# One block for all stages of a hybrid decoder layer, with another order at the first attention units and of the last loads

## The chip, the cores and the metric

The kernel runs on the 8 cores of one Trainium2 chip. Every core works on its own 256 of the 2048 tokens; nothing is exchanged between cores. The metric is the device time in microseconds of the slowest core. Engines are named as the profile names them: PE (TensorE, with its weight loads as PEld), DVE (VectorE), ACT (ScalarE), POOL (GpSimd) and SP (SyncE, which issues the loads).

## The reference, cut to what matters

```python
def _layer(x, mem, w_in, w_a2, b_a, gla_nw, w_mkv, w_out, ln_g, ln_b):
    proj = x @ w_in                                     # (2048,1024) @ (1024,3088)
    gq, gk, gv, gg, ga, sq, sk, sv, sg, mq, mg = _split_cols(proj)
    log_a = log_sigmoid(ga @ w_a2 + b_a) / 16
    o_gla = rmsnorm_per_head(_gla(gq, gk, gv, log_a)) * gla_nw   # gated linear attention
    o_sb  = _stick_breaking(sq, sk, sv)                 # 4 heads of 64
    o_mem = _mem_attn(mq, mem, w_mkv)                   # softmax over 256 memory tokens
    mix = concat(o_gla * silu(gg), o_sb * silu(sg), o_mem * silu(mg))
    return _layer_norm(ALPHA * x + mix @ w_out, ln_g, ln_b)

# stick-breaking, strictly causal (s < t):
#   beta[t,s] = sigmoid(q_t . k_s / 8)
#   A[t,s]    = beta[t,s] * prod_{s<j<t} (1 - beta[t,j]);   o_t = sum_s A[t,s] v_s
```

All data is fp32. A product on PE is made of three passes over high and low words (`three_passes`): ACT rounds a tensor to its high word, DVE subtracts to get the low one.

## The kernel before, in words

A core holds 256 own tokens (two tiles of 128) and walks back over up to seven earlier pairs of tiles ("pair j", 256 tokens each). There are four functions, each a stage:

- `project_own`: projections of the own tokens and of the memory, in units `gk, ga, gq, mq, sq, gv0, km, vm, sv, sk` on PE. While the last units run, it also makes the linear attention inside the tile (level banks, DVE's `overlay` into `att`) and the memory attention. `sk` (the own keys) is the last unit, with other PE work in between; its last twelve matmuls are the stage's last.
- `stick_prefix`: stick-breaking attention, in 32 units n = 4 j + h over pairs j and heads h. A unit is: `scores` (PE) into `zs`, `sigmoids` (ACT) into `beta` and `keep`, for pair 0 a causal mask (POOL), `weights` (DVE: a scan over `keep` and a product with `beta` into `prod`), `turn` (four PE transposes into `tb`), `round_wT` (ACT) and `split_wT` (DVE), `weighted_sum` (PE into `ob`). Between these PE runs `products(j+1)`: the 144 matmuls that project keys, values and linear-attention keys (`gla`) of the next pair, a quarter in each unit, half ahead of `turn` and half behind. `split_keys` (DVE) and `round_keys` (ACT) prepare a pair's keys; `split_x` and `round_x` prepare the tokens two pairs ahead, a quarter in each unit, and PE waits for all four quarters at the first unit of the next pair.
- `gla_prefix`: the linear attention's state over the seven earlier pairs (`outer`, matmuls into `mt`), then `s_ps` = `mt` times the value weights `w_gv`. It stands in the same block as `stick_prefix`, so that engines go from one to the other without meeting.
- `finish_own`: state update, RMS norm, output projection with `w_out` (`project`), residual and layer norm.

Every engine runs its instructions in the order in which they are written; waits are on semaphores. A block ends with a meeting of all engines: there is one behind `project_own` (line 91, before L1128) and one behind `gla_prefix` (L1954, before L1847). PSUM banks and buffers are reused between stages, which the meetings make safe. For pair 0 POOL masks all of `beta` and `keep`, 2 x 128x256 each, and DVE and PE work on the full 256 keys of both query tiles. The first quarter of `products(1)`, which is 24 `gla` and 12 key matmuls, runs ahead of the first scores. SP issues the loads of one queue in order; the second load of the value weights `w_gv` comes last, after `nw`, `ln_w` and `ln_c`.

Of the kernel before, what the change touches and what calls it, by code (L numbers as in the profile page):

```python
# [12 lines left out]
P = 128  # L13
# [52 lines left out]
def project_own(nc, ins, ident, later, x_hi, x_lo, x_raw, wk, wvka, q_both, gate, gv, qs, att, kd, end_decay, mem_out, o_sb, state, scratch, units_ps, k_ps):  # L66
# [24 lines left out]
    with ExitStack() as ctx:  # L91
        sb = lambda n, s, d=F32: ctx.enter_context(nc.sbuf_tensor(n, s, d))
        sem = lambda n: ctx.enter_context(nc.semaphore(n))
# [28 lines left out]
        kd_ps = bank[:, 0, 0:W]  # L122
        mo_ps = bank[:, 0, :].rearrange("p (s c) -> p s c", s=TILES)
        lev_ps = lambda b: bank[:, 1 + b % 2, :]
        wide_ps = bank[:, 3:5, :]
# [18 lines left out]
        block = ctx.enter_context(nc.Block())  # L144
# [409 lines left out]
        def _(pe):  # L554
# [118 lines left out]
            def turn_keys():  # L673
# [21 lines left out]
                (3, lambda: memory_output(1)))  # L695


def stick_prefix(nc, ins, x_hi, x_lo, x_raw, wk, wvka, q_both, v_ps, kt_ps, ident, k_all, ga_all, o_sb, gate, w2_raw, w2, low_0, low_t, k_ps, block, sems):
# [13 lines left out]
    with ExitStack() as ctx:  # L712
# [28 lines left out]

        HEAD_ROWS = [(slice(half * DH, (half + 1) * DH), slice(half, None, 2)) for half in range(2)]
        QUARTERS = SB_H

# [45 lines left out]
        def _(sp):  # L790
            for n in range(1, NPRE + NG + 2):

                if RS < n < NPRE + RS:
                    sp.wait_ge(x_split, QUARTERS * (n - RS))
                elif n >= NPRE + RS:
                    sp.wait_ge(gw_split, n - NPRE - RS + 1)
# [39 lines left out]
        def _(act):  # L836
# [7 lines left out]
            def sigmoids(n):  # L844
                act.wait_ge(z_ready, n + 1)
                if n >= SIG:
                    act.wait_ge(w_done, n - SIG + 1)
# [5 lines left out]
            def round_keys(j):  # L853
                if j:
                    act.wait_ge(kt_ready, j)
# [6 lines left out]
            def round_values(j):  # L862
                if j:
                    act.wait_ge(v_ready, j)
# [10 lines left out]
            def round_wT(n):  # L875
                act.wait_ge(w_turned, n + 1)
                if n >= 2:
                    act.wait_ge(av_done, n - 1)
                nc.scalar.activation(wT[0][:, n % 2], tb[:, :].rearrange("p (i t q) -> p i t q", i=2, t=TILES), ACT.Copy  # L879
                                     ).then_inc(wt_rounded, 1)  # L880
# [27 lines left out]

            round_keys(0)
            sigmoids(0)  # L910
            round_values(0)
            sigmoids(1)
            for n in range(NUNIT):
# [5 lines left out]
                if h == 1 and j + 1 < NPAIR:  # L919
# [24 lines left out]
                if (j, h) == (LAST, 1):  # L944
# [4 lines left out]
                    last.then_inc(low_rounded, 1)  # L949
                if j + 2 < NPAIR:  # L950
# [9 lines left out]
        def _(dve):  # L960
# [20 lines left out]
            def weights(n):  # L981
# [9 lines left out]
                if j == 0:  # L991
                    nc.vector.memset(prod[:, s, :, OWN:OWN + 1], 1.0)
# [3 lines left out]
                for t in range(TILES):  # L996
                    k = keep[:, ring, t, :][:, ::-1]
                    last = nc.vector.tensor_tensor_scan(prod[:, s, t, 0:OWN][:, ::-1], k, k,  # L998
# [4 lines left out]
                nc.vector.tensor_tensor(prod[:, s, :, 1:OWN + 1], beta[:, ring], prod[:, s, :, 1:OWN + 1],  # L1003
                                        ALU.mult).then_inc(w_done, 1)

            def split_wT(n):
                dve.wait_ge(wt_rounded, n + 1)
                nc.vector.tensor_tensor(wT[1][:, n % 2], tb[:, :].rearrange("p (i t q) -> p i t q", i=2, t=TILES),  # L1008
                                        wT[0][:, n % 2].bitcast(F32), ALU.subtract).then_inc(wt_done, 1)
# [25 lines left out]

            split_keys(0)
            split_values(0)
            weights(0)
            for n in range(NUNIT):
# [3 lines left out]
                if h == 1 and j + 1 < NPAIR:  # L1043
# [14 lines left out]
                if n == NUNIT - 2:  # L1058
                    split_low(3)
                if j + 2 < NPAIR:  # L1060
# [16 lines left out]
        def _(pe):  # L1077
            def products(j):
# [16 lines left out]
                def gla(i):  # L1095
                    by_token(k_ps[:, 0:HW + RANK], i, slice(HW, VKA), (k_taken, 2 * (j - 1) + i), k_ready)

                if j == 1:
                    gla(0)
                for a in range(2):  # L1100
                    keys(a)
                if j > 1:
                    gla(0)
                for i in range(2):
                    by_token(v_ps[:, i * HW:(i + 1) * HW], i, slice(0, HW), (v_taken, j) if i == 0 else None,
                             v_ready if i else None)
# [40 lines left out]
            def turn(n):  # L1147
# [3 lines left out]
                for i in range(2):  # L1151
                    for t in range(TILES):
# [4 lines left out]
            def weighted_sum(n):  # L1157
# [4 lines left out]
                for i in range(2):  # L1162
                    for part in range(2):

                        last = nc.tensor.matmul(ob[:, h, :], v_both[:, j % 2, i, h, :, :].rearrange("p b d -> p (b d)"),
                                                wT[part][:, n % 2, i].rearrange("p t q -> p (t q)"),
# [20 lines left out]
            AT_START = len(todo := products(1)) // 4  # L1187
            run(todo, 0, AT_START)
            scores(0)
            scores(1)  # L1190
            for n in range(NUNIT):
                j, h = divmod(n, SB_H)
                if j < LAST:
                    todo = products(j + 1)[0 if j else AT_START:]
# [820 lines left out]
```

## Time and profile before

| | |
|---|---|
| median of 3 runs | 383.67 us (383.64 to 385.42) |
| the profiled execution | 383.85 us |
| its span on the slowest core (core 7), first to last instruction | 382.1 us |
| spans of the eight cores | 379.4 to 382.1 us |
| busy share of PE, DVE, ACT, POOL on core 7 | 93%, 73%, 57%, 8% |

The span is 1.75 us shorter than the execution's time, and what is worked out from the trace is added to that. PE is the busiest engine; its ends are modelled and its matmuls overlap, so what it loses is read from idle time and from starts, not from the busy share. A wait is read from the idle time ahead of an instruction, and from the engine that ended it.

### The profile page before, as it was taken

To read this page: it belongs to the slowest core of one execution; us is meant where nothing else is said; L and a number is where in the kernel's file an instruction comes from. 1 tells how busy PE (TensorE), PEld (TensorE's weight loads), DVE (VectorE), ACT (ScalarE), POOL (GpSimd) and SP (SyncE) were. 2 spreads that over 40 slices of the span, in tenths; PEclk is the share of its full clock that TensorE was granted. 3 is DMA by queue.
4 is the path that set the end of the run, shared out by engine and by line. 5 is a ranking of instruction groups with operands and counts; after the bars stand their busy time and mean duration, and the time that the engine had idled before them with its cause. 6 is when DMAs were issued, how large, how long until landed. Compare 5 with 4: busy or idle time off the path is not lost. (4 is left out here: it accounts for less than half of the span.)

```text
span 382.1 us, 7049 instructions; the slowest of 8 cores (379.4 to 382.1 us)
## 1 busy us (share of the span) xinstructions
PE 357.2 (93%) x2828; PEld 348.2 (91%) x2828; DVE 279.5 (73%) x486; ACT 217.5 (57%) x387; POOL 32.4 (8%) x56
## 2 busy tenths in 40 slices
PE   2999999997899999999999999999999999968992
PEld 2999999987899999999999999999999999967881
DVE  3678988866978668677677767967866788376846
ACT  4477798745655454454545546555697787356401
POOL 8600000036300000000000000000100000000002
PEclk9999999999999999999999999999999999989997
DMA  7987850023030030301102030323438699500002
GB/s 213 297 257 245 265 174 3 0 81 153 2 110 3 3 110 2 111 0 38 74 3 111 1 111 2 115 106 111 124 120 307 230 300 306 158 0 2 0 0 110
DMA packets 6961, 41.61 MB, mean 109 GB/s; under 512 B 897, under 2 KB 1170, under 8 KB 2578
## 3 DMA queue, kind: packets, MB, share of 16 engines
q1 hardware_dynamic: 6498, 40.13, 32.0%
q10 hardware_dynamic: 432, 1.05, 0.7%
q8 instruction: 22, 0.36, 0.4%
q14 instruction: 9, 0.07, 0.1%
HBM read 40.13 MB, written 1.05 MB: 108 GB/s over the span
## 5 line engine op out<-in xcount | busy, mean ns | idle before, releaser
L850 ACT ACTIVATE beta<-zs 128x512 f32<-128x512 f32 x32 | 19.2, 601 | 57.8 <-PE zs L1144 55.2
L1008 DVE TENSOR_TENSOR wT_lo<-tb,wT_hi 128x512 fp32r<-128x512 f32 x32 | 22.1, 691 | 32.8 <-ACT wT_hi L879 32.4
L998 DVE TENSOR_TENSOR_SCAN prod<-keep,carry 128x256 f32<-128x256 f32 x56 | 38.9, 736 | 0.0
L879 ACT ACTIVATE wT_hi<-tb 128x512 fp32r<-128x512 f32 x32 | 19.2, 600 | 29.9 <-PE tb L1154 29.7
L1128 PE MATMUL k_ps<-wvka_hi,x_hi 128*128 128x272 f32 x112 | 33.4, 298 | 0.3 <-PEq L91 0.3
L1548 PE MATMUL mt<-kd_hi,x_hi 128*128 128x256 f32 x112 | 31.9, 285 | 0.6 <-DVE kd_lo L1427 0.6
L1128 PE MATMUL k_ps<-wvka_lo,x_hi 128*128 128x272 f32 x112 | 32.4, 289 | 0.0
L1128 PE MATMUL k_ps<-wvka_hi,x_lo 128*128 128x272 f32 x112 | 32.3, 288 | 0.0
L1128 PE MATMUL kt_ps<-x_hi,wk_hi 128*128 128x256 f32 x112 | 32.1, 287 | 0.0
L1128 PE MATMUL v_ps<-wvka_hi,x_hi 128*128 128x256 f32 x112 | 32.0, 286 | 0.0
L1128 PE MATMUL kt_ps<-x_lo,wk_hi 128*128 128x256 f32 x112 | 31.8, 284 | 0.0
L1128 PE MATMUL kt_ps<-x_hi,wk_lo 128*128 128x256 f32 x112 | 31.7, 283 | 0.0
L1128 PE MATMUL v_ps<-wvka_hi,x_lo 128*128 128x256 f32 x112 | 31.7, 283 | 0.0
L1548 PE MATMUL mt<-kd_lo,x_hi 128*128 128x256 f32 x112 | 31.7, 283 | 0.0
L1548 PE MATMUL mt<-kd_hi,x_lo 128*128 128x256 f32 x112 | 31.6, 283 | 0.0
L1128 PE MATMUL v_ps<-wvka_lo,x_hi 128*128 128x256 f32 x112 | 31.4, 281 | 0.0
L1548 PEld LDWEIGHTS mt<-kd_hi,x_hi 128*128 128x128 f32 x112 | 21.4, 191 | 0.9 <-issue 0.9
L1003 DVE TENSOR_TENSOR prod<-beta,prod 128x512 f32<-128x512 f32 x32 | 21.9, 684 | 0.0
L1128 PEld LDWEIGHTS k_ps<-wvka_hi,x_hi 128*128 128x128 f32 x112 | 21.1, 189 | 0.5 <-issue 0.5
L1548 PEld LDWEIGHTS mt<-kd_lo,x_hi 128*128 128x128 f32 x112 | 21.4, 191 | 0.0
L1128 PEld LDWEIGHTS kt_ps<-x_hi,wk_hi 128*128 128x128 f32 x112 | 21.4, 191 | 0.0
L1548 PEld LDWEIGHTS mt<-kd_hi,x_lo 128*128 128x128 f32 x112 | 21.4, 191 | 0.0
(351 smaller groups left out, 1241.5 us busy)
## 6 DMA issues: line engine op xcount, KB each, us to landing
x_raw<-in_xT SPq DMA_DIRECT2D x7, 1024.0 KB, 4.9
x_raw<-in_x_pre SPq DMA_DIRECT2D x7, 1024.0 KB, 6.9
x_raw<-in_w_gate SPq DMA_DIRECT2D x4, 1024.0 KB, 4.8
wo_raw<-in_w_out SPq DMA_DIRECT2D x4, 1024.0 KB, 9.1
x_raw<-in_w_vka SPq DMA_DIRECT2D x2, 1056.0 KB, 7.3
x_raw<-in_x_gk SPq DMA_DIRECT2D x4, 512.0 KB, 6.3
x_raw<-in_w_own SPq DMA_DIRECT2D x2, 1024.0 KB, 6.5
third_raw<-in_w_own SPq DMA_DIRECT2D x2, 512.0 KB, 10.9
```

The lines of the kernel that those rows point to most:

```text
L850: nc.scalar.activation(beta[:, s], z, ACT.Sigmoid, scale=SCALE)
L879: nc.scalar.activation(wT[0][:, n % 2], tb[:, :].rearrange("p (i t q) -> p i t q", i=2, t=TILES), ACT.Copy).then_inc(wt_rounded, 1)
L998: last = nc.vector.tensor_tensor_scan(prod[:, s, t, 0:OWN][:, ::-1], k, k, 1.0 if j == 0 else before[:, t, :], ALU.mult, ALU.bypass)
L1003: nc.vector.tensor_tensor(prod[:, s, :, 1:OWN + 1], beta[:, ring], prod[:, s, :, 1:OWN + 1], ALU.mult).then_inc(w_done, 1)
L1008: nc.vector.tensor_tensor(wT[1][:, n % 2], tb[:, :].rearrange("p (i t q) -> p i t q", i=2, t=TILES), wT[0][:, n % 2].bitcast(F32), ALU.sub ...
L1128: last = nc.tensor.matmul(out, a, b, start=start, stop=stop)
L1548: last = nc.tensor.matmul(mt[:, k, :], x, kd, start=(p == 0 and i == 1 and k % 2 == 0 and n == 0), stop=(p == NPRE - 1 and i == 1 and k % ...
```

## The change

All four stages stand in one block, and the two meetings fall away. In their place each reader of a reused buffer waits for the semaphore of what used it before (`keys_free`, `own[...]`, `prefix[...]`). The PSUM banks of `project_own` are renumbered (the memory scores take banks 0 and 1, the level banks 3 and 4 of its five). Then:

- At the head of `stick_prefix` ACT and DVE take the own values ahead of the own keys, and PE starts `products(1)` with 24 value matmuls in place of the 24 `gla` and 12 key ones.
- In unit 0 PE runs 60 matmuls of `products(1)`, 36 ahead of `turn(0)` and 24 behind it; units 1 to 3 run 20 each. So the keys of pair 1 are complete in unit 0, and `round_keys(1)` and `split_keys(1)` move from unit 1 to the end of unit 0.
- For pair 0 only the diagonal blocks are masked, one 128x2x128 select for `keep` and one for `beta`; tile 0's scan, product, transposes and weighted sum leave out keys 128 to 255, which are masked for it.
- POOL's fills of `k_lo`, `low_0` and `low_t` and SP's loads of pairs 2 and 3 no longer wait for the first meeting, only for their buffers.
- SP issues `w_gv` ahead of `nw`, `ln_w` and `ln_c`.

```diff
-        block = ctx.enter_context(nc.Block())          # project_own's, and finish_own's: both gone
+        def keys_free(engine):
+            engine.wait_ge(own["s_ready"], TILES)
+            engine.wait_ge(own["m_done"], TILES)
+            engine.wait_ge(own["same_done"], 1)
+        def triangles(x):
+            return x.rearrange("p t (i c) -> p (t i) c", c=P)[:, ::TILES + 1, :]
+        def seen(j, t):
+            return OWN if j else (t + 1) * P
...
+            keys_free(pool)
             for (_, heads), (others, _) in zip(HEAD_ROWS, HEAD_ROWS[::-1]):
                 nc.gpsimd.memset(k_lo[others, :, heads, :].bitcast(F32), 0.0).then_inc(k_padded, 1)
...
-                for t in range(TILES):
-                    for buf, fill in ((beta, 0.0), (keep, 1.0)):
-                        part = buf[:, n % SIG, t, :]
-                        last = nc.gpsimd.affine_select(out=part, in_=part, compare_op=ALU.is_gt, fill=fill, base=t * P,
-                                                       pattern=[[-1, OWN]], channel_multiplier=1)
+                for buf, fill in ((keep, 1.0), (beta, 0.0)):
+                    part = triangles(buf[:, n % SIG])
+                    last = nc.gpsimd.affine_select(out=part, in_=part, compare_op=ALU.is_gt, fill=fill, base=0,
+                                                   pattern=[[0, TILES], [-1, P]], channel_multiplier=1)
...
+            round_values(0)
             round_keys(0)
             sigmoids(0)
-            round_values(0)
             sigmoids(1)
...
+            split_values(0)
             split_keys(0)
-            split_values(0)
+            dve.wait_ge(own["overlaid"], own["overlays"])
+            dve.wait_ge(own["mo_read"], TILES)
...
-                if h == 1 and j + 1 < NPAIR:
+                if h == 1 and 1 <= j < NPAIR - 1:
                     split_keys(j + 1)                   # round_keys likewise on ACT
...
+                if n == 0:
+                    split_keys(1)                       # behind split_wT(0); round_keys(1) behind round_wT(0)
...
-            AT_START = len(todo := products(1)) // 4
-            run(todo, 0, AT_START)
+            todo = products(1)
+            first = [0, KC * 3, *(len(todo) - KC * 5 // 2 * (SB_H - 1 - n) for n in range(SB_H))]
+            pe.wait_ge(*own["split_done"]("next"))
+            pe.wait_ge(*own["taken"]("sq"))
+            run(todo, 0, first[1])
             scores(0)
             scores(1)
...
-                half = len(todo) // 2
+                half = len(todo) // 2 if n else len(todo) - KC * 3
...
                 sp.dma_start(x_raw[p % 2], ins["x_pre"][p]).then_inc(x_loaded[p % 2], 16)
+                if p == NPRE - 1:
+                    sp.wait_ge(kd_done, K_READ + 1)
+                    sp.dma_start(wv_raw, ins["w_gv"][0]).then_inc(wv_loaded, 16)
...
-            sp.wait_ge(kd_done, K_READ + 1)
-            sp.dma_start(wv_raw, ins["w_gv"][0]).then_inc(wv_loaded, 16)
...
+            pe.wait_ge(prefix["ahead_split"], 1)        # finish_own, ahead of the first project()
+            pe.wait_ge(prefix["w_split"], EARLY + 1)
```

The order of the instructions, at three places. First PE, from the last matmuls of `sk` into `stick_prefix`; `v_ps` holds values, `k_ps` the linear-attention keys, `kt_ps` keys. Before:

```order
L609 MATMUL kt_ps<-x_hi,wk_hi 128x256
L609 MATMUL kt_ps<-x_lo,wk_hi 128x256
L609 MATMUL kt_ps<-x_hi,wk_lo 128x256
L91 UNCONDITIONAL_BRANCH
L1076 UNCONDITIONAL_BRANCH [waits barrier_Pool_Activation_PE_DVE_SP_release]
L1128 MATMUL k_ps<-wvka_hi,x_hi 128x272
L1128 MATMUL k_ps<-wvka_hi,x_lo 128x272
L1128 MATMUL k_ps<-wvka_lo,x_hi 128x272
```

After:

```order
L608 MATMUL kt_ps<-x_hi,wk_hi 128x256
L608 MATMUL kt_ps<-x_lo,wk_hi 128x256
L608 MATMUL kt_ps<-x_hi,wk_lo 128x256
L1122 UNCONDITIONAL_BRANCH
L1177 MATMUL v_ps<-wvka_hi,x_hi 128x256 [waits v_taken,own_evacuated,own_split]
L1177 MATMUL v_ps<-wvka_hi,x_lo 128x256
L1177 MATMUL v_ps<-wvka_lo,x_hi 128x256
```

The meeting is gone, and PE goes on with values once the own ones are out of `v_ps`.

DVE at the same place, up to the end of unit 0's `weights` (`prod` is its result). Before:

```order
L91 UNCONDITIONAL_BRANCH
L959 UNCONDITIONAL_BRANCH [waits barrier_Pool_Activation_PE_DVE_SP_release]
L969 TENSOR_TENSOR k_lo<-kt_ps,k_both 64x2x256 [waits kt_rounded]
L969 TENSOR_TENSOR k_lo<-kt_ps,k_both 64x2x256
L973 CAST k_both<-k_both 64x2x256 x2
L978 TENSOR_TENSOR v_both<-v_ps,v_both 128x8x64 [waits v_rounded]
L992 MEMSET prod 128x2 [waits masked]
L998 SCALAR_TENSOR_TENSOR prod<-keep 128x256 x2
L1002 COPY carry<-prod 128x2 [waits scanned]
L1003 TENSOR_TENSOR prod<-beta,prod 128x2x256
```

After:

```order
L995 UNCONDITIONAL_BRANCH
L1014 TENSOR_TENSOR v_both<-v_ps,v_both 128x8x64 [waits v_rounded]
L1005 TENSOR_TENSOR k_lo<-kt_ps,k_both 64x2x256 [waits kt_rounded]
L1005 TENSOR_TENSOR k_lo<-kt_ps,k_both 64x2x256
L1009 CAST k_both<-k_both 64x2x256 x2
L1029 MEMSET prod 128x1 [waits masked,mo_read,overlaid]
L1029 MEMSET prod 128x1
L1035 SCALAR_TENSOR_TENSOR prod<-keep 128x128
L1035 SCALAR_TENSOR_TENSOR prod<-keep 128x256
L1039 COPY carry<-prod 128x2 [waits scanned]
L1042 TENSOR_TENSOR prod<-beta,prod 128x128
L1042 TENSOR_TENSOR prod<-beta,prod 128x256
```

The values moved ahead of the keys, the meeting is gone, and the scan and the product are shorter for tile 0.

SP's last loads. Before:

```order
L1295 DMA x_raw<-in_x_pre 128x2048 [waits xn_split]
L1301 DMA nw<-in_gla_norm_w 128x1
L1301 DMA ln_w<-in_ln_g 128x1024
L1301 DMA ln_c<-in_ln_b 128x1024
L1303 DMA k_all<-in_w_gv 128x2048 [waits kd_done]
```

After:

```order
L1351 DMA x_raw<-in_x_pre 128x2048 [waits xn_split]
L1354 DMA k_all<-in_w_gv 128x2048 [waits kd_done]
L1360 DMA nw<-in_gla_norm_w 128x1
L1360 DMA ln_w<-in_ln_g 128x1024
L1360 DMA ln_c<-in_ln_b 128x1024
```

The value weights (into `k_all`'s place) moved ahead of three loads.

## Rows read from the trace of the kernel before

**Rows 1.** The page, part 1: busy time (share of the span) and instructions of each engine.

```profile
PE 357.2 (93%) x2828; PEld 348.2 (91%) x2828; DVE 279.5 (73%) x486; ACT 217.5 (57%) x387; POOL 32.4 (8%) x56
```

**Rows 2.** Windows: us, length, busy (instructions) PE, PEld, DVE, ACT, POOL; clock; DMA.

```profile
114.00:200.00 86.00, 86.00 (x721) 86.00 (x720) 62.67 (x125) 42.03 (x86) 0.00 (x0) 1.00 0.12 41
```

**Rows 3.** Waits, core 7: who waited for whom, us in total, times, longest.

```profile
PE s_ps L1615 <- DVE kd_hi L1487: 3.0, 1, 3.0
...
PE tb L1154 <- DVE prod L1003: 1.7, 1, 1.7
...
PE mix_bank L1847 <- PEq L1954: 1.5, 1, 1.5
...
PE zs L1143 <- DVE k_lo L969: 1.4, 1, 1.4
...
PE zs L1143 <- ACT keep L851: 0.7, 1, 0.7
...
PE k_ps L1128 <- PEq L91: 0.3, 1, 0.3
```

**Rows 4.** The same view of core 3.

```profile
PE v_ps L588 <- DVE wvka_lo L417: 8.9, 1, 8.9
...
PE s_ps L1615 <- DVE kd_hi L1487: 0.3, 1, 0.3
```

**Rows 5.** Cores: span from first to last instruction, mean granted clock.

```profile
core 3: 379.9 us, clock 0.996
...
core 7: 382.1 us, clock 0.989
```

**Rows 6.** Timeline, core 7: start, us, engine line operation, [idle before it <- releaser].

```profile
82.46 1.95 POOL L812 MEMSET k_lo<- 64x1024 f32 x2 [66.48 <-POOLq L91]
...
82.47 1.20 ACT L859 ACTIVATE k_both<-kt_ps 64x512 fp32r<-64x512 f32 x2 [2.53 <-PEq L91]
...
83.71 1.39 DVE L969 TENSOR_TENSOR k_lo<-kt_ps,k_both 64x512 fp32r<-64x512 f32 x2 [2.19 <-ACT k_both L859]
85.13 1.69 DVE L973 CAST k_both<-k_both 64x512 fp32r<-64x512 f32 x2
...
87.71 0.60 ACT L850 ACTIVATE beta<-zs 128x512 f32<-128x512 f32 x1 [4.04 <-PE zs L1144]
...
88.87 0.40 POOL L821 TENSOR_SCALAR_AFFINE_SELECT beta<-beta 128x256 f32<-128x256 f32 x1 [2.77 <-ACT keep L851]
...
100.27 0.86 DVE L973 CAST k_both<-k_both 64x512 fp32r<-64x512 f32 x2
...
109.23 0.69 DVE L1008 TENSOR_TENSOR wT_lo<-tb,wT_hi 128x512 fp32r<-128x512 f32 x1 [1.20 <-ACT wT_hi L879]
109.84 0.68 DVE L964 TENSOR_TENSOR x_lo<-x_raw,x_hi 128x512 fp32r<-128x512 f32 x1
...
111.12 0.28 PE L1128 MATMUL kt_ps<-x_hi,wk_hi 128*128 128x256 f32 x1
```

**Rows 7.** Line 998 alone: duration ns min/median/max, first and last start.

```profile
L998 DVE TENSOR_TENSOR_SCAN prod<-keep x8: 664/685/918, 90.4 to 103.0; 128x256 f32<-128x256 f32 x8
```

**Rows 8.** DMA issues between 316.7 and 319 us: size, us from issue to landing.

```profile
x_raw<-in_x_pre SPq DMA_DIRECT2D x1, 1024.0 KB, 7.5
...
k_all<-in_w_gv SPq DMA_DIRECT2D x1, 1024.0 KB, 14.6
```

**Rows 9.** Timeline, core 7, around the value weights.

```profile
316.75 0.33 SPq L1295 DMA_DIRECT2D x_raw<-in_x_pre  x1
...
333.40 1.91 ACT L1399 ACTIVATE x_hi<-k_all 128x2048 fp32r<-128x2048 f32 x1 [4.55 <-DMA k_all<-in_w_gv]
...
335.35 2.29 DVE L1484 TENSOR_TENSOR x_lo<-k_all,x_hi 128x2048 fp32r<-128x2048 f32 x1 [4.96 <-ACT x_hi L1399]
```

**Rows 10.** Tile s_ps on PE: duration ns min/median/max, first and last start; core 3, then core 7.

```profile
L1615 PE MATMUL s_ps<-x_hi,mt_hi x8: 280/283/357, 337.7 to 342.8; 128*128 128x256 f32 x8
...
L1615 PE MATMUL s_ps<-x_hi,mt_hi x8: 282/322/415, 338.4 to 345.0; 128*128 128x256 f32 x8
```

More of the change, by code:

```diff
@@ L878, in round_wT @@
                     act.wait_ge(av_done, n - 1)
-                nc.scalar.activation(wT[0][:, n % 2], tb[:, :].rearrange("p (i t q) -> p i t q", i=2, t=TILES), ACT.Copy
-                                     ).then_inc(wt_rounded, 1)
+                for i, first in turned(n):
+                    last = nc.scalar.activation(wT_words(0, n)[:, i, first:], turned_words()[:, i, first:], ACT.Copy)
+                last.then_inc(wt_rounded, 1)
             def round_gate_weights(g):
@@ L991, in weights @@
                 if j == 0:
-                    nc.vector.memset(prod[:, s, :, OWN:OWN + 1], 1.0)
+                    for t in range(TILES):
+                        nc.vector.memset(prod[:, s, t, seen(0, t):seen(0, t) + 1], 1.0)
                 else:
@@ L1002, in weights @@
                 nc.vector.tensor_copy(before, prod[:, s, :, 0:1]).then_inc(carried, 1)
-                nc.vector.tensor_tensor(prod[:, s, :, 1:OWN + 1], beta[:, ring], prod[:, s, :, 1:OWN + 1],
-                                        ALU.mult).then_inc(w_done, 1)
+                for tiles in ([slice(t, t + 1) for t in range(TILES)] if j == 0 else [slice(0, TILES)]):
+                    keys = seen(j, tiles.start)
+                    last = nc.vector.tensor_tensor(prod[:, s, tiles, 1:keys + 1], beta[:, ring, tiles, 0:keys],
+                                                   prod[:, s, tiles, 1:keys + 1], ALU.mult)
+                last.then_inc(w_done, 1)
             def split_wT(n):
                 dve.wait_ge(wt_rounded, n + 1)
-                nc.vector.tensor_tensor(wT[1][:, n % 2], tb[:, :].rearrange("p (i t q) -> p i t q", i=2, t=TILES),
-                                        wT[0][:, n % 2].bitcast(F32), ALU.subtract).then_inc(wt_done, 1)
+                for i, first in turned(n):
+                    last = nc.vector.tensor_tensor(wT_words(1, n)[:, i, first:], turned_words()[:, i, first:],
+                                                   wT_words(0, n)[:, i, first:].bitcast(F32), ALU.subtract)
+                last.then_inc(wt_done, 1)
             def sum_output(dve, c):
@@ L1151, in turn @@
                 for i in range(2):
-                    for t in range(TILES):
+                    for t in range(i if n < SB_H else 0, TILES):
                         at = (i * TILES + t) * P
@@ L1162, in weighted_sum @@
                 for i in range(2):
+                    first = i * P if n < SB_H else 0
                     for part in range(2):
[L1165 to L1166 removed]
+                        last = nc.tensor.matmul(ob[:, h, first:], v_both[:, j % 2, i, h, :, :].rearrange("p b d -> p (b d)"),
+                                                wT_words(part, n)[:, i, first:],
                                                 start=(n < SB_H and h % 2 == 0 and i == 0 and part == 0),
@@ L1192, in _ @@
                 j, h = divmod(n, SB_H)
-                if j < LAST:
-                    todo = products(j + 1)[0 if j else AT_START:]
+                if j == 0:
+                    todo = products(1)[first[h + 1]:first[h + 2]]
+                elif j < LAST:
+                    todo = products(j + 1)
                     share = len(todo) // SB_H
@@ L1639, in subtract_references, with finish_own @@
                                    ALU.subtract)
-def finish_own(nc, ident, gate, gv, qs, att, kd, end_decay, o_sb, k_all, x_hi, x_lo, wk, w_raw, w_early, late, x_own, nw, ln_w, ln_c, out):
+def finish_own(nc, ident, gate, gv, qs, att, kd, end_decay, o_sb, k_all, x_hi, x_lo, wk, w_raw, w_early, late, x_own, nw, ln_w, ln_c, out, block, prefix):
     AHEAD = range(GLA_H, KC)
@@ L1952, in hybrid_layer @@
                  (ln_w[:, :], ins["ln_g"][0].partition_broadcast(P)), (ln_c[:, :], ins["ln_b"][0].partition_broadcast(P))]
-        gla_prefix(nc, ins, x_hi, x_lo, x_raw, wk, k_all, ga_all, ident, later, w2_parts, low_0, low_t, low_words, k_ps, gate, gv, mem_out, o_sb, w_raw, w_early, late, loads, block, stick)
+        prefix = gla_prefix(nc, ins, x_hi, x_lo, x_raw, wk, k_all, ga_all, ident, later, w2_parts, low_0, low_t, low_words, k_ps, gate, gv, mem_out, o_sb, w_raw, w_early, late, loads, block, sems, stick)
+        middle.close()
+        finish_own(nc, ident, gate, gv, qs, att, kd, end_decay, o_sb, k_all, x_hi, x_lo, wk, w_raw, w_early, late, x_own, nw, ln_w, ln_c, out, block, prefix)
         merged.close()
-        middle.close()
-        finish_own(nc, ident, gate, gv, qs, att, kd, end_decay, o_sb, k_all, x_hi, x_lo, wk, w_raw, w_early, late, x_own, nw, ln_w, ln_c, out)
 def build_program(nc):
```

86 lines of the change are left out of this document (54 added, 32 removed).

## The prediction

> **What bounds the kernel now.** I read the page's busy times first: PE 93% of core 7's span, DVE 73%, the others less [rows 1]. Then I asked for windows. From 114 to 200 us PE never stops: 721 matmuls in 86.00 us, or 0.119 us each [rows 2]. A stage like that gains nothing from an earlier input, so what there is to gain is PE's idle time, and the view of waits lists it: on core 7 waits of 0.3, 0.7, 1.7 and 1.4 us at the head of the attention units, 3.0 us ahead of `s_ps`, 1.5 us ahead of the last stage [rows 3]. All six are where the change puts its hand. Two of them (0.3 and 1.5) end with PE's own sequencer behind a meeting, the others with DVE or ACT. Last I read the cores: core 7 is the slowest with 382.1 us, core 3 has 379.9 [rows 5]. Core 3 waits only 0.3 us ahead of `s_ps`, because it started 2 us later: its first matmul waits 8.9 us for loads [rows 4]. So the 3.0 us of core 7 are not what all cores can lose, and the forecast has to be made for the core that is slowest afterwards.
>
> **The change part by part.** I walk along core 7's clock and compare when the first matmul of `products(2)` starts, since from there on the work of all kinds is equal: at 111.12 before [rows 6].
>
> *Meeting and keys.* All engines restart at about 82.5 (ACT at 82.47 [rows 6]), PE after a wait of 0.3 [rows 3], so `sk` is complete at 82.2. ACT rounds the keys in 1.20, DVE takes the low words in 1.39, then copies (the CASTs) [rows 6]. The first pair of CASTs took 1.69, a later one 0.86; during the first POOL was filling `k_lo` and what follows it, from 82.46 on [rows 6]. That filling moves to about 71, under `project_own`, so I take 0.86: 82.2 + 1.2 + 1.4 + 0.9 = 85.7, scores at 85.8. Meanwhile the own values, whose unit was done 20 us earlier, are rounded by ACT and split by DVE as their first work, and PE runs 24 value matmuls, 24 x 0.119 = 2.9, from 82.3 to 85.2; it waits 0.6 for the keys. In the kernel before scores began at 87.0 behind 36 matmuls.
>
> *First sigmoids.* Scores of units 0 and 1 are eight matmuls, 1.0, to 86.8. From the start of scores to the start of `beta` I allow 0.7 (87.71 less 87.0 [rows 6]), and two sigmoids take 1.1; scores of unit 2 wait for them until 87.7. That wait of 0.7 [rows 3] stays, as 0.9. To 88.2.
>
> *Masks and weights of pair 0.* POOL had four selects of 128x256 a unit at 0.40 [rows 6]; now two of as many elements (128x2x128). A select of that shape is not in the trace: between 0.40 and 0.80 for two if the split costs nothing, 1.6 if it saves nothing; I take 0.8, since the elements are as many. DVE's scan of 128x256 takes at least 0.66 [rows 7]; one of 128x128 lies between half of that and the whole, and I take 0.37, near the half, since a scan goes element by element. A DVE operation of 128x512 counts 0.6 from start to start (109.23 to 109.84 [rows 6]), so `weights` (two scans, a small copy, a product) comes to some 2.2 in later pairs, and for pair 0 it falls from 2.0 to 1.7. Unit 0: sigmoids 87.6, masks 88.5, weights 90.5, if POOL's next masks slow the first scans as they did before (0.918 against 0.664 [rows 7]). PE has 36 key matmuls (4.3) ahead of `turn(0)` and comes to it at 92.5: the 1.7 wait is gone, with a margin of 2.0.
>
> *Keys of pair 1 in unit 0.* Twelve more key matmuls end at 94.4. ACT, which stands waiting for them, needs 1.2, DVE 1.39 and 0.86: 98.1. PE reaches scores(4), which need these keys, at about 99.5 (12 + 10 + 10 products, two turns, scores, one weighted sum). The 1.4 wait is gone, with a margin of 1.4. What is queued behind ACT's wait is a quarter of x and sigmoids(3), whose scores come at 95.8, later than the keys: no cost. Behind DVE's wait stand a quarter of x and weights(2): this is the new late chain. From 98.1 DVE has four quarters of x (0.6 each [rows 6]), weights of units 2, 3 (1.7 each) and 4 (2.2), three splits of `wT` (0.5 for three quarters of the columns): 98.1 + 9.5 = 107.6, and PE may not start `products(2)` before that last quarter of x. PE alone would be there at 107.4 (one transpose of four and some columns of the weighted sum fewer in each unit: 0.15 x 4). So `products(2)` starts at 107.8: a gain of 111.1 - 107.8 = 3.3 on every core. From there PE is the bound again, since DVE has a quarter of its time free [rows 1].
>
> Where DVE and POOL overlap, the row shows the CAST pair at 1.69 beside POOL's fills and 0.86 without them [rows 6]. The Trainium skill (SBUF — State Buffer, section Who interferes with whom) says that copies and casts of DVE in a two-port mode and any POOL instruction shut each other out of a shared port pair for the whole instruction, and that a DVE instruction with two SBUF inputs conflicts only with a POOL instruction that reads. By that rule the fills cost nothing under `project_own`, where DVE runs no CAST at 71 us, but the CASTs of pair 1, at 97.2 to 98.1, may now meet POOL's masks of unit 3; the trace agrees with its first half as far as the CASTs go. This is the second rival below, priced there from rows.
>
> *Value weights.* The load of `x_pre` issued at 316.75 lands 7.5 later, at 324.3; `w_gv`, behind two more loads of 0.5 MB, takes 14.6 from its issue, and ACT begins to round it at 333.40 after 4.55 of waiting [rows 8, 9]. Ahead of `ln_w` and `ln_c` it would land some 4 us earlier, about 329. ACT may round it once pair 5's `outer` is done, 48 matmuls or 5.7 before PE's stop at 335.2, so 329.5 to 331.5; DVE splits to 333.9 and takes `mt` from 334, and PE goes on at 335.2 without its wait. On core 7 that is 3.0. After its wait core 7 ran at half clock: first to last of the same eight matmuls took 6.6 us there and 5.1 on core 3 [rows 10], another 1.5 that goes too. Core 3 has only its 0.3 [rows 4]. `nw`, `ln_w` and `ln_c` now land last, at about 333, where ACT's rounding of the output weights needs them at 336: hidden.
>
> *Last meeting.* PE's 1.5 [rows 3] goes, and the tail of pipeline drain behind it, 0.1: state update, first projections and ACT's rounding start with the data. ACT and DVE start some 0.3 later against PE than now; the projections that wait for them have over a microsecond.
>
> **The sum.** Every core loses 3.3 + 1.6 = 4.9. Core 7: 382.1 - 4.9 - 3.0 - 1.5 = 372.7. Core 3: 379.9 - 4.9 - 0.3 = 374.7, which makes it the slowest; with the 1.75 outside the span (383.85 against 382.1) 376.4. That profiled execution is 0.2 above the median, so I say **376.3**. Its own range is 375.2 to 377.3, for half a microsecond at the head and half in how late the slowest core's first loads are.
>
> **The rivals.**
> - *DVE becomes the bound of pair 0.* It is already the later one, so each tenth of POOL's disturbance shows. Priced: the CAST pair again at 1.69 (+0.8), two scans at 0.918 (+0.5): 377.6. For it: four unit masks still lie between 87 and 98.5. Against: half as many as before.
> - *The wait for `s_ps` stays*, because something other than the load ends it (ACT, in order behind its roundings). Then core 7 stays slowest: 382.1 - 4.9 + 1.75 = 378.9. Against: ACT was idle for 4.55 there, ended by the load [rows 9].
> - *The head doesn't do what it says*: the waits removed come back under other names (keys at 85.8, the x quarter) and only the meeting and the loads count: 376.3 + 3.3 = 379.6.
> - *Slower: PE's clock falls at the head.* Two waits stand close together there (0.6 and 0.9). If the clock falls to 1.2 GHz and stays for a stretch L, L/2 is lost; the gain of 7.4 is gone from L = 15 us on, and the whole of units 0 to 3, 20 us at full speed, would cost 20 and give 396. Against: the one such stretch cost 1.5 behind a wait of 3.0 [rows 3, 10], while waits of 1.7 and 1.4 left the clock at full.
>
> **How the numbers follow.** Forecast 0.64, DVE 0.17, `s_ps` wait 0.09, head 0.08, slower 0.02. The range from 374.2 (the head's remaining waits of 1.5 gone too, or loads half a microsecond kinder) to 379.0 takes in the first three. Half a per cent, about what a measurement of this kernel can tell from no change, is 1.9 us: all but the last case are faster by more, and I leave 0.02 between. Faster 0.96, same 0.02, slower 0.02.
>
> **What would show it.** In the profile afterwards: no wait of PE on `prod` and none on `k_lo` beyond 0.7; `products(2)` 3.3 earlier; no idle time ahead of `s_ps` and no stretch below full clock there on any core; the first state matmul directly behind the last of `s_ps`. I am wrong if PE waits for the x quarter by over a microsecond, if POOL's selects take as long as before, or if DVE's instructions between 71 and 75 us grow under POOL's fills, since PE's waits of 0.2 to 0.3 there show that chain to be nearly the bound.

## The result, and the profile after the change

| | before | after |
|---|---|---|
| median of the runs shown | 383.65 us (383.55 to 385.42) | 378.78 us (377.09 to 381.50) |
| the profiled execution, its span | 383.85, 382.1 on core 7 | 377.60, 375.9 on core 2 |
| busy share of PE, DVE | 93%, 73% | 94%, 74% |

The ratio of the runs is 0.9885 (95% interval 0.9844 to 0.9925): faster, as forecast, but by 4.9 us where 7.4 was forecast. Laid on the 383.67 of the prediction the ratio gives 379.3, 0.3 above the end of the range. Executions in a second, slower state, in which the cores of one die run at a lower clock, are left out of all medians and ratios here: two of the first repeat below, one of the last version and one of the kernel before.

The view of cores of the changed kernel, which answers to [rows 5]:

```profile
core 0: 375.8 us, clock 0.994
core 1: 374.1 us, clock 0.994
core 2: 375.9 us, clock 0.995
core 3: 373.9 us, clock 0.996
...
core 7: 374.7 us, clock 0.996
```

No core has the clock of 0.989 that core 7 had. PE's waits on core 7 answer to [rows 3] (engine, tile and line, what ended the wait; total, times, longest):

```profile
PE v_ps L587 <- DVE wvka_lo L416: 8.5, 1, 8.5
PE own_bank L635 <- ACT k_all L339: 0.8, 1, 0.8
PE zs L1192 <- ACT keep L880: 0.7, 1, 0.7
...
PE zs L1192 <- issue: 0.5, 1, 0.5
...
PE tb L1203 <- DVE wT_lo L1049: 0.2, 1, 0.2
PE kt_ps L1177 <- DVE x_lo L1000: 0.2, 1, 0.2
```

The waits on `prod` (1.7), `k_lo` (1.4), ahead of `s_ps` (3.0) and `mix_bank` (1.5) are gone. Of the new lines, the 0.5 ahead of `zs` is the wait for the keys, forecast as 0.6, and the 0.2 on `x_lo` the one ahead of `products(2)`. A third was not forecast: 0.8 ahead of `own_bank` at L635, the turn of the memory probabilities in `project_own`, a stage in which the change moved, beside bank numbers and SP's loads, only POOL's fills. The timelines of DVE, POOL and ACT there, core 7 (start, duration, instruction, in brackets the idle time ahead of it), first DVE's short product before, then after:

```profile
73.60 0.17 DVE L448 TENSOR_SCALAR top<-top 128x4 f32<-128x4 f32 x1
```

```profile
73.42 1.23 DVE L444 TENSOR_REDUCE top<-own_bank 128x4 f32<-128x1024 f32 x1
73.94 0.53 POOL L842 MEMSET low<- 113x512 f32 x1
74.41 1.17 POOL L843 MEMSET low_words<- 113x1280 f32 x1
74.68 0.92 DVE L447 TENSOR_SCALAR top<-top 128x4 f32<-128x4 f32 x1
...
75.64 0.47 ACT L339 ACTIVATE k_all<-own_bank,top 128x256 f32<-128x256 f32 x1 [2.31 <-DVE top L447]
```

A product of four elements a partition takes 0.92 us in place of 0.17. It ends at 75.60, and POOL's fill of `low_words` at 75.58. ACT's exponentials wait for it, and PE for them.

PE's timeline gives the stage times on every core, from starts of matmuls. The rows for core 7 before:

```profile
70.52 0.28 PE L629 MATMUL own_bank<-mem_words_hi,mem_words_lo 128*128 128x256 f32 x1
...
81.89 0.28 PE L609 MATMUL kt_ps<-x_hi,wk_lo 128*128 128x256 f32 x1
...
87.03 0.28 PE L1143 MATMUL zs<-k_both,q_both 128*128 128x256 f32 x1
...
122.17 0.28 PE L1143 MATMUL zs<-k_both,q_both 128*128 128x256 f32 x1
...
335.09 0.28 PE L1548 MATMUL mt<-kd_hi,x_lo 128*128 128x256 f32 x1
338.39 0.36 PE L1615 MATMUL s_ps<-x_hi,mt_hi 128*128 128x256 f32 x1 [3.01 <-DVE kd_hi L1487]
...
345.55 0.28 PE L1615 MATMUL s_ps<-wk_hi,low_words 128*128 128x256 f32 x1
347.36 0.66 PE L1847 MATMUL mix_bank<-gv,kd 128*64 128x128 f32 x8 [1.53 <-PEq L1954]
```

And after:

```profile
71.60 0.28 PE L628 MATMUL own_bank<-mem_words_hi,mem_words_lo 128*128 128x256 f32 x1
...
83.71 0.28 PE L608 MATMUL kt_ps<-x_hi,wk_lo 128*128 128x256 f32 x1
...
87.64 0.36 PE L1192 MATMUL zs<-k_both,q_both 128*128 128x256 f32 x1 [0.52 <-issue]
...
121.08 0.28 PE L1192 MATMUL zs<-k_both,q_both 128*128 128x256 f32 x1
```

```profile
334.00 0.28 PE L1605 MATMUL mt<-kd_hi,x_lo 128*128 128x256 f32 x1
334.12 0.28 PE L1672 MATMUL s_ps<-x_hi,mt_hi 128*128 128x256 f32 x1
...
339.74 0.28 PE L1672 MATMUL s_ps<-wk_hi,low_words 128*128 128x256 f32 x1
339.94 0.66 PE L1906 MATMUL mix_bank<-gv,kd 128*64 128x128 f32 x8
```

In both lists the first is the last matmul of the memory scores, the second the last of `sk`, then come scores(0), scores(8), the last of `mt`, the first and the last of `s_ps` and the first of the state update. Stretch A runs from the last matmul of the memory scores to the last of `sk`, B from there to scores(0), C to scores(8), D from the last `mt` to the first `s_ps`, E over `s_ps`, F from its last matmul to the state update. Where one number stands, the eight cores agree within 0.05:

| stretch, us | A | B | C | D | E | F |
|---|---|---|---|---|---|---|
| before | 11.37 | 5.14 | 35.11 | 0.61 to 3.30 | 5.69 (7.17 on cores 4, 7) | 1.81 |
| after | 12.11 | 3.93 | 33.44 | 0.12 | 5.62 | 0.21 |
| difference | +0.74 | -1.21 | -1.67 | -0.49 to -3.18 | -0.07 (-1.55) | -1.60 |

Scores(8) to the last `mt` takes 212.9 us in both, the tail from the state update on 34.7 to 35.0. So each core lost 3.8 us by A, B, C, E and F alone, and what its wait for `w_gv` had been by D.

### The profile page after: what moved, and what is told of

Its sections match the earlier page's. It is cut to its first block, busy times and chain, and to the rows that moved or that the text cites. A ratio compares the mean times of both kernels' runs of the same rounds, so it can differ in the third digit from the quotient of the medians.

```text
span 375.9 us, 7033 instructions; the slowest of 8 cores (373.5 to 375.9 us)
## 1 busy us (share of the span) xinstructions
PE 354.3 (94%) x2824; PEld 345.1 (92%) x2824; DVE 278.3 (74%) x498; ACT 217.6 (58%) x391; POOL 28.5 (8%) x48
## 4 chain that ended last, share of the span: by engine, by line
PE 71%; DVE 12%; ACT 7%; DMA 6%; issue 3%; SPq 0%; DVEq 0%; ACTq 0%
PE kt_ps L1177 14%; PE v_ps L1177 12%; PE mt L1605 10%; PE k_ps L1177 9%; PE mix_bank L1933 6%; PE ob L1215 3%; PE tb L1203 3%; DMA x_raw<-in_x_gk 2%; DMA x_raw<-in_w_own 2%; DMA x_raw<-in_w_vka 2%; PE kt_ps L608 2%; DVE x_lo L416 2%; PE zs L1192 2%; PE cum L1591 2%; PE zs L1193 2%
## 5 line engine op out<-in xcount | busy, mean ns | idle before, releaser
L1049 DVE TENSOR_TENSOR wT_lo<-tb,wT_hi 128x512 fp32r<-128x512 f32 (+2 forms) x36 | 21.8, 616 | 32.1 <-ACT wT_hi L913 31.8
L913 ACT ACTIVATE wT_hi<-tb 128x512 fp32r<-128x512 f32 (+2 forms) x36 | 19.0, 540 | 30.8 <-PE tb L1203 30.7
L1042 DVE TENSOR_TENSOR prod<-beta,prod 128x512 f32<-128x512 f32 (+2 forms) x36 | 21.7, 612 | 0.0
L1177 PEld LDWEIGHTS v_ps<-wvka_hi,x_hi 128*128 128x128 f32 x112 | 21.2, 189 | 0.3 <-issue 0.3
```

The source lines that it names most:

```text
L913: last = nc.scalar.activation(wT_words(0, n)[:, i, first:], turned_words()[:, i, first:], ACT.Copy)
L1042: last = nc.vector.tensor_tensor(prod[:, s, tiles, 1:keys + 1], beta[:, ring, tiles, 0:keys], prod[:, s, tiles, 1:keys + 1], ALU.mult)
L1049: last = nc.vector.tensor_tensor(wT_words(1, n)[:, i, first:], turned_words()[:, i, first:], wT_words(0, n)[:, i, first:].bitcast(F32), AL ...
L1177: last = nc.tensor.matmul(out, a, b, start=start, stop=stop)
```

## The experiments

All twelve kernels were run beside the kernel before on the same chip, in three groups of four; its medians there were 382.29, 383.63 and 381.51. On the chip of the second group TensorE's granted clock was 0.81 to 0.88 from 38 to 62 us on every core, so that group is compared by the stretches above, which lie at full clock but where it is said otherwise, and not by its times.

**What the fills cost, and how.** `again`, `again_2` and a first variant with two of the three fills later:

> The changed kernel once more, for the spread of its core spans and its waits. Theory 'lateness passes': after the change nothing at the end waits for a load any more, so each core's span is a constant, some 366.2 us in the first trace, plus its waits for the first loads; in each run the slowest core is the one whose loads came last, and the spans of the eight cores lie 2 to 6 us apart. Median core 374 to 375, time of the run 377 to 381.5, that is 2.0 to 4.5 above the median core with 1.7 outside the span among it. Rival 'half clock': the core that sticks out ran a stretch at 1.2 GHz; then its waits for first loads are like the others' and a window of its trace shows a granted clock near one half.

> The changed kernel, with POOL filling only k_lo early; low_0 and low_t are filled after unit 11's scores, where DVE has slack. Theory 'fills': DVE's top<-top near 74.7 goes back from 0.92 to about 0.17 us, PE's wait for turn_probs (own_bank, L635 of the changed kernel) from 0.8 to 0.2, and every core's span shrinks by 0.6 to 0.7 us against the changed kernel; span less first-load waits 365.5 instead of 366.2. Rival: the delay comes from elsewhere (one block, renumbered PSUM banks), then the wait stays at 0.8 and the constant at 366.2.

```diff
-            nc.gpsimd.memset(low_0[:, :].bitcast(F32), 1.0).then_inc(low_set, 1)
-            nc.gpsimd.memset(low_t[:, :].bitcast(F32), 1.0).then_inc(low_set, 1)
             for n in range(SB_H):
...
+            pool.wait_ge(z_ready, 3 * SB_H)
+            nc.gpsimd.memset(low_0[:, :].bitcast(F32), 1.0).then_inc(low_set, 1)
+            nc.gpsimd.memset(low_t[:, :].bitcast(F32), 1.0).then_inc(low_set, 1)
```

`again`: 376.52 us, ratio to the kernel before 0.9855 (0.9832 to 0.9878). `low_late`: 376.61, ratio 0.9848 (0.9826 to 0.9871). The two intervals overlap, so the verdict rests on the traces: A is 12.11 on every core of `again`, 11.34 to 11.38 on every core of `low_late`, and all else is equal. That is 0.75, a little over the 0.6 to 0.7 that the theory 'fills' expected; span less first-load waits came out 1.1 lower (364.9 against 366.0 on average), but that difference varies by up to 1.0 between the cores of one run, the stretch by 0.04, and I go by the stretch. Repeated on another chip:

> The changed kernel a third time, beside the next three. From the traces so far: from the last matmul of the memory scores to the last of sk 12.11 us, from there to the first scores 3.93, to scores of unit 4 13.71, to unit 8 19.73 on every core. What differs between runs is how late the first loads are. Theory 'first loads alone': the slowest core of the profiled run is the one with the longest waits for first loads, and its time less 1.7 less these waits is 366.0. Rival 'a stretch at 1.2 GHz on one core': the slowest core's clock is under 0.992 and span less first-load waits is over 367 there.

> low_late once more, on the same chip as again_2. The traces of the first run say 0.75 us less on every core (12.11 becomes 11.36), so the time should be 0.5 to 1.0 below that of again_2.

376.76 (ratio 0.9864, 0.9835 to 0.9893) and 375.88 (0.9847, 0.9818 to 0.9876): 0.9 less in the medians, again with overlapping intervals, and 0.75 less in A again.

Whether the fill shuts out a form of operation or DVE as a whole was asked with the fill left where it is:

> The changed kernel, all fills early, but the short operation of DVE that met POOL's last fill, top<-top, written as a product of two tensors instead of a tensor with a constant. Theory 'only some forms of DVE operation are shut out by a fill of POOL': it takes 0.2 us beside the fill as it does without one, and the wait ahead of turn_probs is gone as in low_late (12.11 becomes 11.36) with the fill still running there. Rival 'any short DVE operation, or DVE's issue as a whole, stands still during that fill': 0.9 and 12.11 as before. Rival 'the fill slows ACT or the semaphores': DVE's operation is short and the wait stays.

```diff
-                nc.vector.tensor_scalar(top[:, s, :], top[:, s, :], -SCALE, None, ALU.mult).then_inc(top_done, 1)
+                nc.vector.tensor_tensor(top[:, s, :], top[:, s, :], minus[:, :], ALU.mult).then_inc(top_done, 1)
```

(`minus` is a small tensor of `-SCALE` that DVE fills at its start.) DVE's and POOL's timelines of `negate_tt`, core 7:

```profile
72.03 1.22 DVE L445 TENSOR_REDUCE top<-own_bank 128x4 f32<-128x1024 f32 x1
73.28 0.16 DVE L449 TENSOR_TENSOR top<-top,minus 128x4 f32<-128x4 f32 x1
...
73.00 1.17 POOL L846 MEMSET low_words<- 113x1280 f32 x1
```

The same product takes 0.16 in the middle of the same fill, A is 11.34 to 11.37, and the kernel takes 375.87 (ratio 0.9844, 0.9812 to 0.9876). So here the form decides: the product of a tensor with a constant, read from and written to SBUF, ends only with the fill; the same product of two tensors does not wait for it. The Trainium skill (SBUF — State Buffer, section Who interferes with whom) lists `tensor_scalar` beside copy and cast among what can take the port pair that DVE shares with POOL; the trace agrees with 0.92 against 0.16.

All fills back at their old place:

> The changed kernel, but POOL starts all its fills only when sk is complete, where they stood before the change. Theory 'fills block DVE wherever a short SBUF operation of DVE meets them': the wait ahead of turn_probs (own_bank) is gone, worth 1.1 us as with low_late (span less first-load waits 364.9 there, 366.0 in the changed kernel), and the CAST pair of split_keys(0) takes 1.69 instead of 0.86 again, 0.8 lost: constant 365.7, near the changed kernel's 366.0. The prediction's own price of the move (saves 0.8, costs nothing) would put it at 366.8. If the fills cost nothing at the CASTs either: 364.9.

```diff
             keys_free(pool)
+            pool.wait_ge(own["acc_ready"], own["unit_at"]["sk"] + 1)
```

A is 11.38 on cores 4 to 7 (11.05 on the others, where the granted clock was 0.81 up to 70 us, into the work ahead of it), and B is 4.89 in place of 3.93: the early fills buy 0.96 at the keys and cost 0.74 under `project_own`, 0.2 net. Then something that I had priced only as an unlikely rival: on cores 0, 4 and 6 stretch C is 34.8 to 34.9 instead of 33.4. PE's waits on core 0 and windows of cores 0 and 1 (busy time of PE, PEld, DVE, ACT, POOL, granted clock, DMA):

```profile
PE zs L1193 <- issue: 1.5, 1, 1.5
PE zs L1193 <- ACT keep L881: 0.7, 1, 0.7
```

```profile
core 0: us, PE busy (x) PEld busy (x) DVE busy (x) ACT busy (x) POOL busy (x), PEclk, DMA share, GB/s
91.60:95.10 3.50, 3.43 (x16) 3.43 (x17) 2.36 (x10) 1.10 (x4) 1.65 (x4) 0.52 0.00 0
```

```profile
core 1: us, PE busy (x) PEld busy (x) DVE busy (x) ACT busy (x) POOL busy (x), PEclk, DMA share, GB/s
91.60:95.10 3.50, 3.50 (x31) 3.50 (x30) 2.87 (x11) 1.11 (x4) 1.31 (x4) 1.00 0.00 0
```

The same 3.5 us hold 31 matmuls on core 1 and 16 on core 0, which ran at 0.52, the level of 1.2 GHz. Ahead of it PE had waited 1.5 and, eight matmuls later, 0.7; so had core 1, whose clock stayed. So here the same waits cost 1.4 to 1.5 more on three cores and nothing more on five.

**The parts of the head.**

> The changed kernel with the order of the head put back: keys ahead of values, 24 gla and 12 key matmuls ahead of the first scores, keys of pair 1 in unit 1, 27 matmuls in each unit. Triangles, one block and early fills stay. The prediction's steps: the wait on k_lo of 1.4 comes back, scores start 1 us later, the wait on prod of 1.7 comes back by 0 to 0.9 since masks and weights are shorter: constant 366.0 + 1.4 to 2.9 = 367.4 to 368.9. Rival 'the order alone buys nothing, the triangles do it': at most 0.5 more, 366.0 to 366.5.

```diff
-                if j == 1:
-                    values(0)
+                if j == 1:
+                    gla(0)
...
-            first = [0, KC * 3, *(len(todo) - KC * 5 // 2 * (SB_H - 1 - n) for n in range(SB_H))]
+            first = [0, *(len(todo) // 4 + len(todo) * 3 // 16 * n for n in range(SB_H + 1))]
...
-            split_values(0)
             split_keys(0)
+            split_values(0)
...
-                if n == 0:
-                    split_keys(1)
```

B is 4.59 and C 33.01: together 37.60 against 37.37. Scores start 0.66 later, and of that 0.43 comes back before scores(8). The rival wins: the order, by itself, buys 0.23. PE's waits on core 7, and where the second lies:

```profile
PE tb L1200 <- DVE prod L1040: 0.8, 1, 0.8
PE zs L1189 <- issue: 0.8, 1, 0.8
```

```profile
100.14 0.85 DVE L1007 CAST k_both<-k_both 64x512 fp32r<-64x512 f32 x2
...
101.10 0.35 PE L1189 MATMUL zs<-k_both,q_both 128*128 128x256 f32 x1 [0.79 <-issue]
```

The matmul at 101.10 is the first of scores(4), and DVE's CAST of pair 1's keys, which it needs, ends at 100.99. So both of the old waits come back, the one for these keys (`k_lo` before) under the name "issue", at 0.8 each in place of 1.4 and 1.7; that masks and weights are shorter would explain the smaller size of the one on `prod`. The new order saves these 1.6 and pays with waits of its own: 0.5 for the own keys and 0.2 on `x_lo` in the view of waits, and, from start to start, gaps of 0.2 at the stage's first matmul and 0.3 ahead of a turn. That is why little is left.

> The changed kernel with whole masks, scans, transposes and weighted sums for pair 0 (triangles undone), the new order kept. The prediction's chain: POOL 0.8 more a unit, DVE 0.3 more for each weights and 0.1 for each split, PE 0.15 more a unit; DVE's chain to the last quarter of x ends 1.3 to 2 later, PE's own comes 0.6 later, so PE's wait on x_lo grows from 0.2 to 0.9 to 1.6 and the constant from 366.0 to 367.3 to 368. Rival 'PE is the bound of pair 0': 0.6 more, 366.6.

```diff
         def seen(j, t):
-            return OWN if j else (t + 1) * P
+            return OWN
         def turned(n):
-            return [(i, i * P) for i in range(2)] if n < SB_H else [(slice(0, 2), 0)]
+            return [(slice(0, 2), 0)]
```

(With it the masks of 128x256, `turn` and `weighted_sum` as before the change.) C is 34.59 in place of 33.44: the triangles are worth 1.15, more than the 0.6 that PE itself saves and a little less than I expected. PE's waits on core 7:

```profile
PE tb L1203 <- DVE wT_lo L1049: 0.8, 2, 0.6
...
PE kt_ps L1177 <- DVE x_lo L1001: 0.4, 1, 0.4
```

They grow on `wT_lo` (0.2 to 0.8) more than on `x_lo` (0.2 to 0.4, where 0.9 to 1.6 was expected). Early fills 0.96, triangles 1.15 and order 0.23, each undone alone, make 2.34 of the 2.88 that B and C lost. The other 0.5, presumably the first meeting and what the parts share, was not separated.

**The later stages.**

> The changed kernel with a meeting of all engines ahead of finish_own again (a second block). The prediction's term: PE's wait of 1.5 ahead of mix_bank and 0.1 of drain come back, 1.6 in all: constant 367.6. Rival 'the drain of the pipeline stays in any case, or the stage catches up with ACT and DVE': less than 0.8.

```diff
+        merged.close()
         middle.close()
+        block = ctx.enter_context(nc.Block())
...
-        merged.close()
```

F is 1.81 on every core in place of 0.21, and PE waits 1.5 ahead of `mix_bank`: the prediction's 1.6 to the tenth.

> The changed kernel, with the load of w_gv behind nw, ln_w and ln_c again, as before the change. Theory 'lateness passes': the wait ahead of s_ps comes back, 2 to 3 us on early cores and 0 to 0.5 on the latest ones, so the median core gets slower by 1.5 to 2.5 (plus about 1.5 where PE's clock falls behind the wait), while the time of the slowest core changes by less, 0 to 1.5. The core spans lie closer together than with w_gv ahead. Theory of the prediction (the early cores lose 3.0, the slowest late one 0.3): the time of the run within 0.5 of the changed kernel's unless a half-clock stretch adds 1.5. Rival 's_ps is not bound by the load': no difference on any core.

```diff
                 sp.dma_start(x_raw[p % 2], ins["x_pre"][p]).then_inc(x_loaded[p % 2], 16)
-                if p == NPRE - 1:
-                    sp.wait_ge(kd_done, K_READ + 1)
-                    sp.dma_start(wv_raw, ins["w_gv"][0]).then_inc(wv_loaded, 16)
...
                         sp.dma_start(place, src).then_inc(later_loaded, 16)
+            sp.wait_ge(kd_done, K_READ + 1)
+            sp.dma_start(wv_raw, ins["w_gv"][0]).then_inc(wv_loaded, 16)
```

379.21 us against 376.52 for `again`, 2.7 slower (2.4 by the ratios, 0.9918 and 0.9855), more than any of the theories allowed for the slowest core. In its trace D is 0.12 to 1.02, with PE's wait ahead of `s_ps` longest (0.6 to 0.7) on cores 1, 5 and 7, three of the four that started latest, 0.2 on cores 2 and 4, and none in the view on 0, 3 and 6. So 'lateness passes' in its second half, that a late core has no such wait, is wrong: it holds in the trace of before [rows 3, 4] and not here. The trace accounts for only 0.8 of the slowest core's time, against D and E of `again`; in three of the six runs behind the 379.21, none of them traced, core 2 alone was slowest with 377.9 to 378.4 at a clock of 0.990 or 0.991. What cost the rest is not shown.

> The kernel before, with only the load of w_gv moved ahead of nw, ln_w and ln_c. The part alone. Theory 'lateness passes': median core 380.2 goes down by 1.5 to 3 (its s_ps wait, 0.3 to 3.0 by core, and the half-clock stretch on some cores), while the slowest core gains 0.5 to 1.5 at most, since a late core had no such wait; ratio to the kernel before 0.996 to 0.999, and core spans further apart than before. Rival 'the wait is worth its full size on the slowest core': ratio 0.990.

The edit is the reverse of the last, on the kernel before. 380.79 us against 382.29, ratio 0.9960 (0.9939 to 0.9981), 1.5 us; D is 0.12 on all cores, and `s_ps` takes 5.62 on all. Of the two theories' sizes (0.5 to 1.5 and 3.8) the first is the nearer. By these two times the move of `w_gv` is worth 1.5 to 2.7 to the slowest core.

**A version that goes on from there.** What PE still waits for at the head is 0.5 and 0.7, and the runs say that PE's idle time there counts:

> low_late with the two holes that PE still has ahead of scores filled with matmuls that are due later anyway: 28 of products(1) ahead of the first scores in place of 24 (the wait of 0.5 for the keys), and 6 more between scores of units 1 and 2 (the wait of 0.7 for the first sigmoid). Theory 'PE's idle time at the head is what counts': PE's two waits go, the stretch from first scores to scores of unit 4 falls from 13.71 to about 12.5, and every core gains up to 1.2 against low_late; the keys of pair 1 come as much earlier, so DVE's chain does too. Rival 'DVE is the bound of pair 0' (the prediction's second case): scores of unit 4 come earlier but the gain is lost again before unit 8, as a longer wait on x_lo or wT_lo; net 0 to 0.4.

```diff
-            first = [0, KC * 3, *(len(todo) - KC * 5 // 2 * (SB_H - 1 - n) for n in range(SB_H))]
+            first = [0, KC * 3 + 4, *(len(todo) - KC * 5 // 2 * (SB_H - 1 - n) for n in range(SB_H))]
...
+                if n == 0:
+                    run(todo, 0, 6)
                 if n + 2 < NUNIT:
                     scores(n + 2)
...
-                run(todo, 0, half)
+                run(todo, 0 if n else 6, half)
```

374.87 us, ratio 0.9823 (0.9794 to 0.9851), against 375.88 for `low_late_2` and 376.76 for the changed kernel on the same chip. C is 32.25 in place of 33.44 on every core. The intervals overlap, and the stretch decides: 1.2, the sum of the two waits, of which nothing is lost again. PE's waits on core 7 that lie behind the first loads, all of them:

```profile
PE mt L1608 <- DVE kd_lo L1487: 0.6, 2, 0.3
PE tb L1204 <- DVE wT_lo L1050: 0.2, 1, 0.2
...
PE kt_ps L1178 <- DVE x_lo L1001: 0.2, 1, 0.2
```

The wait on `x_lo` has not grown, though PE comes 1.2 earlier: DVE's chain starts with the keys, and these come earlier too.

## Why the prediction was right in its direction and wrong in its size

**Right, by the forecast's own numbers.** Keys at the first scores 3.6 behind `sk` (3.93 from start to start, of which 0.28 is the matmul's own length). The waits on `prod` and `k_lo` gone, the first sigmoid's kept at 0.7. Masks at 0.40 to 0.61 a select up to unit 2, two a unit; the scan of 128x128 at 0.42 for 0.37. CAST pairs of 0.86, for pair 0 and for pair 1, where POOL's mask of unit 3 does come near (DVE and POOL, core 7 after):

```profile
99.02 0.86 DVE L1009 CAST k_both<-k_both 64x512 fp32r<-64x512 f32 x2
99.91 0.78 DVE L1000 TENSOR_TENSOR x_lo<-x_raw,x_hi 128x512 fp32r<-128x512 f32 x1
100.62 0.60 DVE L1035 TENSOR_TENSOR_SCAN prod<-keep 128x128 f32<-128x128 f32 x1
...
99.58 0.56 POOL L848 TENSOR_SCALAR_AFFINE_SELECT keep<-keep 128x256 f32<-128x256 f32 x1 [4.54 <-ACT keep L880]
100.10 0.85 POOL L848 TENSOR_SCALAR_AFFINE_SELECT beta<-beta 128x256 f32<-128x256 f32 x1
```

The CASTs, which came first, kept their 0.86, and the select that began beside them took 0.56 for 0.41. The next one took 0.85, beside a quarter of x with 0.78 (0.68 in the later quarters) and a scan with 0.60 (0.42 in unit 3). The last meeting was forecast as 1.6 and is 1.6 (`meet_last`). No wait and no half clock at `s_ps`, where ACT's rounding of `w_gv` is released by PE and not by the load, 5.7 before the end of PE's last `mt`, as in the forecast's earliest case:

```profile
328.62 1.92 ACT L1456 ACTIVATE x_hi<-k_all 128x2048 fp32r<-128x2048 f32 x1 [0.85 <-PE mt L1605]
```

Of the rivals 'the wait for `s_ps` stays' is refuted by D, and 'DVE becomes the bound' by `fill_holes`. That the measured 379.3 lies beside the 379.6 of 'the head doesn't do what it says' is chance: the head gave 2.9 of its 3.3.

**The step that failed: POOL's fills "cost nothing under `project_own`, where DVE runs no CAST at 71 us".** They cost 0.74 on every core. I had looked for CASTs and passed over a `tensor_scalar` of four elements, a form that the list named under `negate_tt` holds beside the CAST, and whose duration hardly shows in a list by busy time. That the chain there was nearly the bound stood in the prediction, among what would make it wrong; the place and sign were right there, and the sum left it out.

**The head** was to give 3.3 and gave 2.9: DVE's chain behind the keys of pair 1 took 10.0 (99.88 to the end of the last quarter of x at 109.89) for 9.5; some 0.3 of that 0.5 lie in the quarter of x and the scan that ran beside POOL's mask of unit 3. How the parts share it was seen wrongly too: I put much of it on the order of keys and values, and that is worth 0.23 beside the triangles' 1.15 and the fills' 0.96. The waits that the order was to remove it did remove, but beside the shorter masks they were 0.8 each (`old_head`).

**The slowest core.** Core 2 after starts like core 3 before (memory scores at 59.09 and 58.96). The forecast for such a core was 379.9 to 374.7; it came to 375.9. Of the 1.2 missing, 0.74 are the fills and 0.4 the head. On the chips of the first and third group the kernel takes 376.52 and 376.76, inside the range. But the kernel before is quicker there too: ratio 0.9855 and 0.9864 where 0.981 was forecast. The rest of that gap is, for the most part, the term for `s_ps`, the second that was mis-sized. The sum set core 7 before, with 4.5 lost there, against a core 3 after; a typical run of the kernel before loses 1.5 to it on its slowest core (`before_wgv`), not the 7.4 - 4.9 = 2.5 that the sum implies. With what was measured, 3.8 + 1.5 = 5.3, and `again` shows 5.5 by its ratio.

**Left open.** In two of the four runs behind the 378.78 one single core needed 378.2 and 379.7, with a clock of 0.991, while the others had 373.3 to 376.2. In the ten runs on which the ratios of `again` and `again_2` rest, no core passed 375.6. Those two runs left no trace. Late first loads, a stretch at 1.2 GHz as in `fills_at_sk`, or both would fit (core 7 of before, with such a stretch at `s_ps`, had a clock of 0.989); I have not told them apart. The half microsecond that the prediction's own range left for late first loads was too little for them in any case.

## What to carry to other kernels

When work is moved on POOL, go through DVE's instructions at the new place one by one, the shortest too: here an operation of four elements ended only with POOL's fill, and the chain behind it waited with it. Undo each part alone before believing its share; here the new order of keys and values, which I had taken for the main part, was worth a fifth of the triangles. And a forecast for eight cores should say what the slowest core of a typical run loses at a place, not what the slowest of one trace lost there.

## What the runs showed of the hardware that I had not expected

- A DVE product with a constant, SBUF to SBUF, 128x4, took 0.92 us beside POOL's fill and ended with it; as a product of two SBUF tensors it took 0.16 inside the same fill.
- Behind two waits of 1.5 and 0.7 us with eight matmuls between them, three of eight cores fell to 1.2 GHz for about 3.5 us (granted clock 0.52 on core 0) and lost 1.4 to 1.5 us each; the other five, with the same waits, did not.
